# Scaling half of the first two x tiles on GpSimd, and another order of rests, modulation and first rows in a gated attention layer

**Profile.** The page is one execution under the profiler, slowest core; times in us unless marked ns, Lnnn a source line. Parts: engine busy times, 40 slices in busy tenths (PEclk is TensorE's granted clock), DMA queues, the critical chain, the costliest instruction groups (busy, mean ns, idle before and its releaser), DMA issues.

```text
span 465.3 us, 7840 instructions; the slowest of 8 cores (462.8 to 465.3 us)
## 1 busy us (share of the span) xinstructions
PE 434.4 (93%) x2810; PEld 383.1 (82%) x2810; DVE 331.3 (71%) x628; ACT 254.7 (55%) x467; POOL 166.5 (36%) x191
## 2 busy tenths in 40 slices
PE   3398999999999999999999999999999999999992
PEld 0397899999999999999877788888767777777881
DVE  1888737787878787845498555866589988736956
ACT  3567753442424242421774667776478788863622
POOL 3254532000000000020265845658445765366450
PEclk9999999999999999999999999999999999999997
DMA  7999574688966675434755454888985667938802
GB/s 200 310 319 338 195 261 106 164 216 216 266 168 211 148 219 173 106 83 88 236 164 157 148 162 139 221 243 263 295 239 193 230 201 249 319 120 252 263 1 90
DMA packets 48175, 92.77 MB, mean 199 GB/s; under 512 B 5301, under 2 KB 32373, under 8 KB 44918
## 3 DMA queue, kind: packets, MB, share of 16 engines
q1 hardware_dynamic: 48138, 92.27, 66.3%
HBM read 72.19 MB, written 20.07 MB: 198 GB/s over the span
## 4 chain that ended last, share of the span: by engine, by line
PE 69%; DMA 9%; DVE 8%; POOL 4%; issue 4%; ACT 3%; SPq 2%; DVEq 0%; POOLq 0%; ACTq 0%
PE ps L1042 14%; PE ps L1043 14%; PE ps L1044 14%; PE ps L1078 5%; PE ps L1076 5%; PE ps L1077 5%; DMA ada_b<-in_ada_t 4%; DMA ada_a<-in_ada_t 4%; PE ps L1351 3%; PE ps L1372 2%; PE ps L1333 2%; DVE h_own L2049 1%; PE ps L1334 1%; DVE neg_m L2040 1%; SPq L769 1%
## 5 line engine op out<-in xcount | busy, mean ns | idle before, releaser
L678 POOL TENSOR_TENSOR wd_lo<-raw,wd_hi 128x512 fp32r<-128x512 f32 (+1 forms) x39 | 56.4, 1446 | 199.0 <-ACT wd_hi L1443 180.8
L1042 PE MATMUL ps<-wd_hi,h_own 128*128 128x512 f32 (+1 forms) x144 | 56.4, 392 | 1.0 <-DVE wd_lo L678 0.9
L1044 PE MATMUL ps<-wd_hi,h_own 128*128 128x512 f32 (+1 forms) x144 | 54.9, 381 | 0.0
L1043 PE MATMUL ps<-wd_lo,h_own 128*128 128x512 f32 (+1 forms) x144 | 54.7, 380 | 0.0
L678 DVE TENSOR_TENSOR wd_lo<-raw,wd_hi 128x512 fp32r<-128x512 f32 (+1 forms) x38 | 33.8, 892 | 26.1 <-ACT wd_hi L1443 17.5
L1443 ACT ACTIVATE wd_hi<-raw 128x512 fp32r<-128x512 f32 x64 | 38.7, 628 | 20.5 <-PE ps L1044 18.4
L2049 DVE TENSOR_TENSOR h_own<-ps,h_own 128x512 fp32r<-128x512 f32 x48 | 31.8, 684 | 6.5 <-ACT h_own L1677 6.2
L1042 PE MATMUL ps<-wv_hi,h_odd 128*128 128x264 f32 (+1 forms) x128 | 36.1, 282 | 0.0
L1043 PE MATMUL ps<-wv_lo,h_odd 128*128 128x264 f32 (+1 forms) x128 | 36.1, 282 | 0.0
L1044 PE MATMUL ps<-wv_hi,h_odd 128*128 128x264 f32 (+1 forms) x128 | 36.1, 282 | 0.0
L1351 PEld LDWEIGHTS ps<-ident,p 128*128 128x128 f32 x224 | 27.1, 140 | 9.9 <-DVE az L2082 2.4
(11 more groups left out here) (317 smaller groups left out, 1346.0 us busy)
## 6 DMA issues: line engine op xcount, KB each, us to landing
raw<-in_w_units SPq DMA_DIRECT2D x52, 512.0 KB, 5.1
v_parts<-v_st SPq DMA_DIRECT2D x16, 512.0 KB, 3.9
kA<-k_parts SPq DMA_DIRECT2D x8, 1024.0 KB
v<-v_parts SPq DMA_DIRECT2D x8, 1024.0 KB, 7.0
xt<-in_x_t SPq DMA_DIRECT2D x7, 1024.0 KB, 8.1
ada_b<-in_ada_t SPq DMA_DIRECT2D x8, 512.0 KB, 17.4
k_parts<-k_hi SPq DMA_DIRECT2D x64, 64.0 KB, 2.6
k_parts<-k_lo SPq DMA_DIRECT2D x64, 64.0 KB, 2.3
```

Source lines behind the costliest of these rows:

```text
L678: engine.tensor_tensor(lo[:, cols], raw_of(u)[:, cols], f32(hi[:, cols]), ALU.subtract).then_inc(done, 1)
L1042: nc.tensor.matmul(o, hi, w_hi, start=begin, stop=False)
L1043: nc.tensor.matmul(o, hi, w_lo, start=False, stop=False)
L1044: return nc.tensor.matmul(o, lo, w_hi, start=False, stop=end)
```

**Old kernel.**

| | before |
|---|---|
| time, median of 3 | 465.4 us (464.87 to 466.46) |
| profiled execution, its own time | 467.09 us |
| its span on the slowest core, 6 | 465.3 us (cores: 462.8 to 465.3) |
| granted TensorE clock, mean of that core | 0.994 |
| busy: PE, VectorE, ScalarE, GpSimd | 434.4, 331.3, 254.7, 166.5 us |
| chain that ended last | PE 69%, DMA 9%, VectorE 8%, GpSimd 4%, issue 4%, ScalarE 3% |

**Computes.**

```
ada = c @ w_ada + b_ada                     # (3 * 1024,)
shift, scale, gate = split(ada, 3)
h = rms_norm(x, g_norm) * (1 + scale) + shift
proj = h @ w_in                             # queries, keys, values, gates of two attention branches
# window attention with sinks and forgetting attention, gated, projected, merged
x = x + gate * (merged @ w_out)
return rms_norm(x, g_final)
```

**Change tried.** It does three things. GpSimd makes the third part of the scaling by 1/rms (channel tiles 4 to 7 of both x tiles), once it has made the first rests of the weights; VectorE no longer does. For k from 4 on, VectorE makes both rests of channel tile k - 1 before the two modulations of tile k; up to tile 3 they alternate as before. On ScalarE the first shift and the first rounded rows of `h_own` come before the rounding of the first key weight, and the rounded rows of `h_odd` before both modulated x.

```diff
--- before.py
+++ after.py
@@ -946,7 +946,12 @@
                             width = hi.shape[-1] // 2
                             cols = slice(half * width, (half + 1) * width)
                             nc.gpsimd.tensor_tensor(lo[:, cols], raw_of(u)[:, cols], f32(hi[:, cols]), ALU.subtract).then_inc(first_lo, 1)
-                gp.wait_ge(xr_ready, 6)
+                    if j == 0:
+                        gp.wait_ge(rstd_kept, 1)
+                        for n in range(2):
+                            x = xt[:, n, SCALED[2], :]
+                            rows = rstd_wide[:, n * PT_:(n + 1) * PT_].unsqueeze(1).to_broadcast([P, KT // 2, PT_])
+                            nc.gpsimd.tensor_tensor(x, x, rows, ALU.mult).then_inc(xr_ready, 1)
                 for u in WA:
                     lo_unit(gp, nc.gpsimd, unit_lo, u)
                 gp.wait_ge(small, SMALL)
@@ -1471,12 +1476,14 @@
                     nc.scalar.activation(shift[:, k:k + 1], ada[:, KT + k:KT + k + 1], ACT.Identity, bias=mod_cols[:, 2, k:k + 1]).then_inc(mod_ready, 1)
                     act.wait_ge(mod_ready, 2 * k + 2)

-                def first_h_of(n, k):
+                def first_h_of(n, k, parts=(0, 1)):

                     act.wait_ge(xr_ready, scaled_parts(n, k))
                     x = xt[:, n, k, :]
-                    nc.scalar.activation(h_of(n)[:, k, 0:PT_], x, ACT.Identity, scale=gain[:, k:k + 1], bias=shift[:, k:k + 1]).then_inc(h_hi if n else own_h_hi, 1)
-                    nc.scalar.activation(x, x, ACT.Identity, scale=gain[:, k:k + 1], bias=shift[:, k:k + 1]).then_inc(x_modulated[n], 1)
+                    if 0 in parts:
+                        nc.scalar.activation(h_of(n)[:, k, 0:PT_], x, ACT.Identity, scale=gain[:, k:k + 1], bias=shift[:, k:k + 1]).then_inc(h_hi if n else own_h_hi, 1)
+                    if 1 in parts:
+                        nc.scalar.activation(x, x, ACT.Identity, scale=gain[:, k:k + 1], bias=shift[:, k:k + 1]).then_inc(x_modulated[n], 1)

                 def h_hi_of(n, tiles):
                     h = h_of(n)
@@ -1524,10 +1531,12 @@
                 act.wait_ge(bias_ready, 1)
                 gain_of(0)
                 hi_unit(WV[0])
+                shift_of(0)
+                first_h_of(0, 0, (0,))
                 hi_unit(WK[0])
-                shift_of(0)
-                first_h_of(0, 0)
-                first_h_of(1, 0)
+                first_h_of(1, 0, (0,))
+                first_h_of(0, 0, (1,))
+                first_h_of(1, 0, (1,))
                 for k in range(1, KT):
                     gain_of(k)
                     shift_of(k)
@@ -1775,12 +1784,8 @@
                 def scale_by_rstd(n, part):

                     k = SCALED[part]
-                    if part < 2:
-                        dv.wait_ge(bc_done, 2)
-                        rstd = ps[:, STAT, n * PT_:(n + 1) * PT_]
-                    else:
-                        dv.wait_ge(rstd_kept, 1)
-                        rstd = rstd_wide[:, n * PT_:(n + 1) * PT_]
+                    dv.wait_ge(bc_done, 2)
+                    rstd = ps[:, STAT, n * PT_:(n + 1) * PT_]
                     nc.vector.tensor_tensor(xt[:, n, k, :], xt[:, n, k, :], rstd.unsqueeze(1).to_broadcast([P, k.stop - k.start, PT_]),
                                             ALU.mult).then_inc(xr_ready, 1)

@@ -1884,12 +1889,15 @@
                         scale_by_rstd(n, part)
                 nc.vector.tensor_copy(rstd_wide, ps[:, STAT, 0:2 * PT_]).then_inc(rstd_kept, 1)
                 for k in range(1, KT):
+                    if k >= 4:
+                        for n in range(2):
+                            first_h_lo_of(n, k - 1)
                     modulation(k, 0)
-                    first_h_lo_of(0, k - 1)
+                    if k < 4:
+                        first_h_lo_of(0, k - 1)
                     modulation(k, 1)
-                    first_h_lo_of(1, k - 1)
-                    if 2 <= k < 4:
-                        scale_by_rstd(k - 2, 2)
+                    if k < 4:
+                        first_h_lo_of(1, k - 1)
                 for n in range(2):
                     first_h_lo_of(n, KT - 1)
                 for b in range(2):
```

**Estimate beforehand.** TensorE was taken to run almost without a gap from the first value product of the second x tile, so a later start carries through: 465.4 + 1.2 + 0.3 = 466.9 us, 8 times in 10 within 464.8 to 468.4.

**Effect.** The edit cost 0.79% of the run time.

The changed kernel takes 469.33 us (median of 4, 469.01 to 470.22), beside 465.7 us of the kernel before (4 executions): ratio 1.0079, 95% interval 1.0065 to 1.0093. It is 3.6 us slower; 466.9 us was forecast, and the measured time lies above the range of 464.8 to 468.4. Executions in which the cores of one or both dies had a lower granted clock are left out of the ratios here.

A forecast was written before the change was run, and what follows sets the result against it.

The forecast's parts named there:

- The loop: From tile 4 on, rests wait for ScalarE's last modulated x and ScalarE for the modulations: 6.4 us from tile 4 to 5.
- The possibility named against it: ScalarE's and VectorE's steps overlap more, the loop closes faster, time 464.0 us; faster by over 0.3% was given 0.13.
- The later start of the value products: TensorE waits for the last modulation, ending at 58.1, and starts near 58.2 instead of 57.03: 1.2 us later.
- The third x: Its last half waits for a rest that comes some 3 us later; 0.3 us was allowed.
- The sum: 465.4 us plus 1.2 us for the later value products plus 0.3 us for the third x: 466.9 us.
- The early part: Ahead of tile 4: two wide scalings leave VectorE, rounded rows come sooner, TensorE's 1.2 us wait at tile 3 goes.

**Why the prediction was wrong.**

The main cause of the loss is the new order of the rests, and it was forecast: from channel tile 4 on VectorE makes both rests of a tile before the next two modulations. The rest of `h_odd` waits for ScalarE's last modulated x, and ScalarE waits for the modulations, so DMA no longer sets the pace. With this order alone the kernel before became 0.73% slower (ratio 1.0073, 1.0044 to 1.0103); with the whole change and the old order put back it stood at 0.9995 (0.9985 to 1.0006). With only the rest that is ready early put ahead it took 0.9986 (0.9973 to 0.9999), so it is the wait, not the place on VectorE, that costs.

What failed is the size. The forecast was 465.4 us, plus 1.2 us because TensorE starts the value products later, plus 0.3 us for the late third x: 466.9 us, with a range of 464.8 to 468.4. The measured median is 469.33 us. The step that failed is the sum: both terms were too small, and the first was a shift read from one core of a late execution and added to a median that goes with an earlier start.

- **The loop: right, in size too.** Forecast were steps of 6.4 and 5.3 us between the first rounded rows of one tile and the next, and 6.0 us from those of tile 6 to the end of the last modulation, 17.7 us from tile 4 on. Measured were 6.34, 5.18 and 6.0 us, 17.5 us in all, the same on every core. The possibility named against it, that the two engines overlap more and the time falls to 464.0 us, did not come: VectorE waited 10.1 us for ScalarE between 38 and 62 us.
- **The later start of the value products: forecast 1.2 us, measured 1.7 us.** The loop was started at 40.4 us by the timeline of the core that was slowest before, whose value products began at 57.03. Measured, tile 4 begins between 38.2 and 41.2 us, and the time goes by the latest core: 41.2 + 17.5 = 58.7, where 58.2 was forecast, so the term is 58.75 - 57.03 = 1.7 us. The rank of the cores changed: the slowest before, core 6, was among the quickest after, with 463.9 us, less than its 465.3 us before.
- **The third x: forecast 0.3 us, with no row under it, and the term that was off most by proportion.** The load waits for the last own rest, it landed at 66.5 instead of 62.5 us on the slowest core, and ScalarE squares it ahead of the first values, so TensorE waited 0.8 us there and 1.3 and 1.4 us on two other cores. Its share can be estimated: the latest start of the value products, 58.75, and the mean of 408.1 us from there to the end before give 466.8 us, where the slowest core took 467.6, so 0.7 to 0.8 us. The same sum gives 1.5 to 1.6 us with the order of the rests alone (60.15 + 408.1 = 468.2, where it took 469.8), and 2.4 us with the second half of the third x loaded in two quarters (57.88 + 408.1 = 466.0, where it took 468.4). The two largest TensorE waits, 2.0 and 1.8 us, were followed by a granted clock of 1.2 GHz for some 3.4 us, which cost nearly as much again; behind the waits of 0.8 to 1.4 us in the changed kernel it stayed at 2.4 GHz. No run keeps the new order and brings the third x in time, so its share is an estimate and not shown apart.
- **The sum.** In the profiled executions the span grew by 2.3 us and the time by 2.5 us, but the medians differ by 3.6 us. The other 1.1 us is the difference between the traces and the medians: the traced execution of the kernel before, 467.09 us, lay 1.4 us above its median of 465.7, that of the changed kernel, 469.59 us, only 0.3 us above its median. A time of 465.7 us goes with a start of the value products near 55.8 us (less the 1.8 us between time and span, less the 408.1 us behind the start), so 57.03 was a late one; that is an estimate, as no such execution was traced. With the terms that the traces show, 1.7 and 0.6 us, the forecast would have stayed inside its range. Why the traced execution of before was late, and how the whole 3.6 us divides between the later start and the third x, stays open.
- **The early part: right that the gain would be lost.** TensorE's wait for the rest of tile 3 (1.2 us) is gone, and tile 4 starts 0.5 us sooner in the mean. A loop behind it swallows that. Scaling on GpSimd alone gave 0.9995 (0.9978 to 1.0013), the new order of the first rows alone 1.0004 (0.9992 to 1.0016): neither part changes the time measurably. One small cost was not forecast: in every kernel that scales on GpSimd the time was 1.87 to 2.14 us above the span of the slowest core, in every other kernel 1.66 to 1.85 us. That is the 0.2 us between 2.3 and 2.5; why it is so was not tried.
- **The range was too narrow above.** It reached 1.5 us over the forecast, for a start of the value products whose spread over the cores was 2.2 us before and is 3.0 us after.

VectorE's subtraction was slowed beside GpSimd's scaling, from 0.42 to 1.4 or 1.5 us. That was the strongest rival cause of the loss. It is real, but it falls where the next modulation has to wait for its DMA, and the scaling alone made the kernel no slower.

**What to carry to other kernels.**

Before work that feeds another engine is moved behind a wait, close the circle on paper: engine A's wait, its steps, engine B's wait, its steps, and compare one turn with the pace of what sets the stage now. Here a turn of 6.3, 5.2 and again 6.3 us, 17.9 in all, took the place of three steps of 13.6 us; putting ahead only the half that is ready early made the turn 4.2 us and cost nothing. In a program on several cores work the sum out for the spread of the cores and not for the slowest one of one trace; before adding a shift read from a trace to a median, look how far the time of the traced execution lies from that median (here 1.4 us). Give a load that hangs on the last step of the stage a row of its own.

**What the runs showed of the hardware.**

A subtraction of two tiles in SBUF on VectorE does not run beside GpSimd's two-input operation: one of 128x256 took 1.48 us instead of 0.42 and ended 0.3 us behind GpSimd's end, whereas the modulation, whose second operand is in PSUM, kept its 1.21 us beside the same scaling. This agrees with the Trainium skill, page "SBUF — State Buffer", section "Who interferes with whom", by which a VectorE instruction with two inputs in SBUF contends with a GpSimd instruction that reads SBUF, and one with at most one such input, outside the modes that use two ports, does not.

GpSimd's multiplication by a row repeated over four channel tiles, 128x1024, took 2.6 us, where VectorE needed 1.21 us for it undisturbed and 2.31 us when it began beside a GpSimd subtraction (30.23 and 35.00 us on core 6 of the kernel before).

The half of the third x, 512 KB, takes a different time to land on different cores of one execution: in the changed kernel it was asked for at 57.98 us on core 0 and in use 4.0 us later (61.97), on core 7 at 59.66 and in use 6.4 us later (66.06), though the DMA engines of core 7 had been busy 2% or less in the stretches from 54 to 62 us. On core 7 they moved nothing from 58 to 62 us, which is until 2.3 us after the load was asked for; on core 0 they were busy 6% from 58 to 59 us and 69% from 59 to 60. So on the late core most of the difference lies ahead of the first bytes. Why was not tried.

TensorE's granted clock fell from 2.4 to 1.2 GHz after waits of 1.8 and 2.0 us in a stage in which it had worked almost without a gap: with the order of the rests alone, core 6 waited until 69.79 us, and the clock was 0.81 in the half microsecond from 71.0 us and 0.50 from 71.5 to 74.5 us. One matmul of 128x256 began every 0.21 us there instead of every 0.12 us. After waits of 0.8, 1.3 and 1.4 us at the same place in the changed kernel, the granted clock stayed at 1.00.
